# Four streams of two banks for the recurrent chunks, and nested loops of two turns for the experts' width classes

### Which function is being tuned?

```python
    def step(state, inp):
        r_t, w_t, k_t, v_t, av_t, bv_t = inp
        sa = jnp.einsum('bhij,bhj->bhi', state, av_t)
        state = state * w_t[:, :, None, :] + sa[..., :, None] * bv_t[..., None, :] + v_t[..., :, None] * k_t[..., None, :]
        y_t = jnp.einsum('bhij,bhj->bhi', state, r_t)
        return state, y_t
...
    def expert_block(args):
        tok, g, e = args
        u = h_pad[tok] @ w1[e] + b1[e]
        glu = jnp.minimum(u[:, :D_FF], SWIGLU_LIMIT)
        lin = jnp.clip(u[:, D_FF:], -SWIGLU_LIMIT, SWIGLU_LIMIT)
        act = glu * jax.nn.sigmoid(SWIGLU_ALPHA * glu) * (lin + 1.0)
        y = act @ w2[e] + b2[e]
        return y * g[:, None].astype(y.dtype)
```

### What does the change do?

The recurrent stage has four streams, a to d, each two steps behind the one before it, and each takes every fourth tile. A stream has two PSUM banks, in one tensor Z: the scores and maps lie in the lower half of each bank, the transposes and the products of the levels in the upper half. Since they share banks, the score matmuls wait until ScalarE has copied the transposes out, and the first level waits for the masked scores. The output maps take the four quarters of the array in turn, VectorE copies the inner part of the output instead of ScalarE, and the read-out of the state is a step of its own, the 19th.

The loops over a width class are nested: five loops of two turns, each with the test of the class around what it holds, in place of four turns around eight.

```diff
--- before.py
+++ after.py
@@ -633,20 +633,27 @@
             at = pe.alloc_register(tag + "at")
             pe.reg_mov(at, 1)
             pe.reg_mov(width, following)
+            def one(w, N):
+                n = pe.snap(at, min_val=1, max_val=N_EXP - 1)
+
+                def read_next():
+                    pe.reg_load(following, T["turns"][0:1, 0, bass.ds(n + 1, 1)])
+                wide(n, N, read_next)
+                pe.reg_mov(width, following)
+                pe.reg_add(at, at, 1)
+
+            def doubled(w, N, level):
+
+                if level == 0:
+                    one(w, N)
+                    return
+                with pe.Fori(0, 2):
+                    with pe.If_eq(width, w):
+                        doubled(w, N, level - 1)
+                    pe.nop()
+
             for w, N in enumerate(WIDTHS):
-                with pe.Fori(0, 4):
-                    with pe.If_eq(width, w):
-                        with pe.Fori(0, N_EXP // 4):
-                            with pe.If_eq(width, w):
-                                n = pe.snap(at, min_val=1, max_val=N_EXP - 1)
-
-                                def read_next():
-                                    pe.reg_load(following, T["turns"][0:1, 0, bass.ds(n + 1, 1)])
-                                wide(n, N, read_next)
-                                pe.reg_mov(width, following)
-                                pe.reg_add(at, at, 1)
-                            pe.nop()
-                    pe.nop()
+                doubled(w, N, N_EXP.bit_length() - 1)
 
         @block.scalar
         def _(act):
...
         streams = []
-        for x in "ab":
+        for x in "abcd":
...
-                "S": [pb("S0"), pb("S1")], "X": pb("X"), "DD": pb("DD"),
+                "Z": ctx.enter_context(nc.psum_tensor(f"k{p}{x}_Z", [P, 2, BANK], F32)),
                 "q": {n: chain[f"{x}_{n}"] for n in names}})
...
-        K_LV, K_W, K_MAPS, K_STATE, K_OUT = range(3 + 2 * LEVELS, 8 + 2 * LEVELS)
-        STAGES = K_OUT + 1
+        K_LV, K_W, K_MAPS, K_STATE, K_OUT, K_Y = range(3 + 2 * LEVELS, 9 + 2 * LEVELS)
+        STAGES = K_Y + 1
+        WAYS = 4
+
+        LOW, HIGH = slice(2 * P, 3 * P), slice(3 * P, 4 * P)
         ST = F["ST"]
         (BE, KE, V, A, LV) = range(5)
         tiles = [(hh, c) for hh in range(2) for c in range(2)]
-        PER = NT // 2
+
+        def part(Z, bank, half, c, hh):
+
+            return Z[rows(c), bank, half.start + hh * CH:half.start + (hh + 1) * CH]
+
+        PER = NT // WAYS
 
         def schedule(stage_of):
 
-            for step in range(PER * STAGES + LAG):
-                for x in range(2):
+            for step in range(PER * STAGES + LAG * (WAYS - 1)):
+                for x in range(WAYS):
                     at = step - LAG * x
                     if 0 <= at < PER * STAGES:
                         n, k = at // STAGES, at % STAGES
-                        stage_of(streams[x], streams[x]["q"], n, 2 * n + x, k)
+                        stage_of(streams[x], streams[x]["q"], n, WAYS * n + x, k)
...
                 for hh in range(2):
-                    last = nc.tensor.matmul(B["DD"][rows(hh), P + c * CH:P + (c + 1) * CH], F["g"][rows(hh), t, c, :],
+                    last = nc.tensor.matmul(B["Z"][rows(hh), 1 - c, 3 * P:3 * P + CH], F["g"][rows(hh), t, c, :],
                                             ST[rows(hh), 2 * t + c, :], start=True, stop=True)
...
-                        pe.wait_ge(q["in_out"], n)
+                        pe.wait_ge(q["y_out"], n)
                     for j, src in enumerate((F["be"][:, tok], F["ke"][:, tok], F["v"][:, tok], F["ar"][:, 0, tok])):
-                        last = nc.tensor.transpose(B["X"][:, j * P:(j + 1) * P], src, T["ident"][:, :])
+                        last = nc.tensor.transpose(B["Z"][:, j // 2, (2 + j % 2) * P:(3 + j % 2) * P], src, T["ident"][:, :])
...
                 elif k == 1:
 
-                    if n:
-
-                        pe.wait_ge(chain["state_added"], 2 * t - 1)
-                        pe.wait_ge(q["y_out"], n)
+                    pe.wait_ge(q["turned_out"], n + 1)
                     for w, held in enumerate((F["bt"], F["kt"])):
...
-                            pe.wait_ge(q["turned_out"], n + 1)
+                            pe.wait_ge(q["rest_masked"], 2 * n + 1)
...
                             last.then_inc(q["d_done"], 1)
+                        if l == 0:
+                            pe.wait_ge(q["rest_masked"], 2 * n + 2)
...
                 elif k == K_MAPS:
                     pe.wait_ge(q["w_out"], n + 1)
-                    for c in range(2):
-                        half, bank = rows(c), B["S"][c]
-                        for hh in range(2):
-                            nc.tensor.matmul(bank[rows(hh), 0:CH], WZ[half, hh, 0, :], sc[half, hh, 1, :], start=True, stop=True)
-                            nc.tensor.matmul(bank[rows(hh), CH:2 * CH], WZ[half, hh, 0, :], tk[half, hh, BE, :],
-                                             start=True, stop=True)
-                            h = bank[rows(hh), 2 * CH:3 * CH]
-                            nc.tensor.matmul(h, tk[half, hh, BE, :], WZ[half, hh, 1, :], start=True, stop=False)
-                            last = nc.tensor.matmul(h, tk[half, hh, KE, :], tk[half, hh, V, :], start=False, stop=True)
-                        last.then_inc(q["q_done"], 1)
-                    for hh, c in tiles:
-                        o = B["X"][rows(c), 2 * P + hh * CH:2 * P + (hh + 1) * CH]
-                        nc.tensor.matmul(o, sc[rows(c), hh, 1, :], WZ[rows(c), hh, 1, :], start=True, stop=False)
-                        last = nc.tensor.matmul(o, sc[rows(c), hh, 3, :], tk[rows(c), hh, V, :], start=False, stop=True)
-                    last.then_inc(q["in_done"], 1)
+                    for hh in range(2):
+                        for held, streamed, first in ((sc[:, hh, 1, :], WZ[:, hh, 1, :], True), (sc[:, hh, 3, :], tk[:, hh, V, :], False)):
+                            for c in range(2):
+                                nc.tensor.matmul(part(B["Z"], c, LOW, c, hh), held[rows(c)], streamed[rows(c)],
+                                                 start=first, stop=not first)
+
+                    def maps(at, held, streamed, start=True, stop=True):
+                        for hh, c in tiles:
+                            last = nc.tensor.matmul(B["Z"][rows(hh), c, at * CH:(at + 1) * CH], held[rows(c), hh, :],
+                                                    streamed[rows(c), hh, :], start=start, stop=stop)
+                        return last
+
+                    W, Zs = WZ[:, :, 0, :], WZ[:, :, 1, :]
+                    maps(0, W, sc[:, :, 1, :])
+                    maps(1, W, tk[:, :, BE, :])
+                    maps(2, tk[:, :, BE, :], Zs, stop=False)
+                    last = maps(2, tk[:, :, KE, :], tk[:, :, V, :], start=False)
+                    last.then_inc(q["q_done"], 1)
                 elif k == K_STATE:
-                    pe.wait_ge(q["q_out"], 2 * n + 1)
+                    pe.wait_ge(q["q_out"], n + 1)
                     pe.wait_ge(chain["state_added"], 2 * t + 1)
                     step(B, t, 0)
-                else:
-                    pe.wait_ge(q["q_out"], 2 * n + 2)
+                elif k == K_OUT:
                     pe.wait_ge(chain["state_added"], 2 * t + 2)
                     if 2 * t + 1 < NCH - 1:
                         step(B, t, 1)
-                        pe.wait_ge(q["h_added"], 2 * n + 2)
-                    for hh, c in tiles:
-                        last = nc.tensor.matmul(B["S"][hh][rows(c), 3 * CH:4 * CH], F["qt"][rows(hh), t, rows(c)],
-                                                ST[rows(hh), 2 * t + c, :], start=True, stop=True)
+                else:
+                    if 2 * t + 1 < NCH - 1:
+                        pe.wait_ge(chain["state_added"], 2 * t + 3)
+                    for c in range(2):
+                        for hh in range(2):
+                            last = nc.tensor.matmul(B["Z"][rows(c), hh, 3 * CH:4 * CH], F["qt"][rows(hh), t, rows(c)],
+                                                    ST[rows(hh), 2 * t + c, :], start=True, stop=True)
                     last.then_inc(q["y_done"], 1)
...
-                    nc.vector.tensor_tensor(Dt[:, :, :], pair(DD[:, 0:P]), Dt[:, :, :], ALU.add
+                    nc.vector.tensor_tensor(Dt[:, :, :], pair(Z[:, 1, LOW]), Dt[:, :, :], ALU.add
                                             ).then_inc(q["dt_ready"], 1)
                     if l < LEVELS - 1:
                         dve.wait_ge(q["d_ready"], LEVELS * n + l + 2)
                     dve.wait_ge(q["dt_ready"], LEVELS * n + l + 1)
                 elif k == K_MAPS:
+                    dve.wait_ge(q["q_done"], n + 1)
+                    nc.vector.tensor_tensor(pair(F["qt"][:, t, :]), Z[:, :, 0:CH], pair(F["ar"][:, 1, t * P:(t + 1) * P]), ALU.add)
```

(73 more changed lines are left out.)

### Where does the old version spend its time?

One profiled execution on the slowest core, in us unless ns is written; L12 is line 12 of the kernel. 1 busy time (PEld: TensorE's weight loads), 2 busy tenths in 40 slices (PEclk: granted clock), 3 DMA queues, 4 the chain that ended last, 5 costly groups with the idle time before them and its releaser, 6 DMA issues. The chain is left out here.

```text
span 3149.6 us, 66420 instructions
## 1 busy us (share of the span) xinstructions
PE 2813.5 (89%) x26577; PEld 2306.5 (73%) x26578; DVE 1498.5 (48%) x4074; ACT 672.4 (21%) x1457; POOL 297.9 (9%) x473
## 2 busy tenths in 40 slices
PE   6977999888888888895899998999999999999995
PEld 4545545347474747455899998989999999999984
DVE  3424777145757565244455554444444444434321
ACT  2213665122222222121111111111111011101100
POOL 0000000001010101112101110110101101001001
PEclk9987999999998989896999999999999999999997
DMA  5000000100000000715999998998999898878631
GB/s 180 0 3 13 1 1 1 33 21 3 21 3 21 12 11 3 279 54 163 298 337 343 339 337 273 323 289 287 301 292 310 270 294 272 288 245 263 211 107 33
DMA packets 390153, 514.58 MB, mean 163 GB/s; under 512 B 20680, under 2 KB 300904, under 8 KB 389992
## 3 DMA queue, kind: packets, MB, share of 16 engines
q1 hardware_dynamic: 368984, 440.39, 42.3%
q0 software_dynamic: 19568, 67.15, 8.4%
q10 hardware_dynamic: 1440, 4.74, 0.4%
HBM read 471.57 MB, written 40.67 MB: 163 GB/s over the span
## 5 line engine op out<-in xcount | busy, mean ns | idle before, releaser
L531 PE MATMUL x_PU<-x_hT,w 128*64 128x112 f32 (+6 forms) x10496 | 985.9, 279 | 49.5 <-issue 48.4
L531 PEld LDWEIGHTS x_PU<-x_hT,w 128*128 128x128 f32 (+1 forms) x10496 | 971.7, 169 | 64.6 <-issue 55.7
L579 PE MATMUL x_PY<-x_act_T,x_w 128*64 128x112 f32 (+7 forms) x4816 | 508.3, 279 | 0.0
L579 PEld LDWEIGHTS x_PY<-x_act_T,x_w 128*128 128x128 f32 (+1 forms) x4816 | 489.4, 175 | 7.5 <-issue 3.0
L663 ACT ACTIVATE x_sig<-x_glu 128x256 f32<-128x256 f32 x256 | 106.7, 417 | 1314.8 <-DVE x_glu L691 1314.8
L691 DVE TENSOR_SCALAR x_glu<-x_PU,x_bias 128x256 f32<-128x256 f32 x256 | 123.9, 484 | 496.5 <-PE x_PU L531 496.5
L708 DVE TENSOR_SCALAR x_yT<-x_PY,x_bias 128x256 f32<-128x256 f32 x256 | 112.1, 480 | 366.0 <-PE x_PY L579 366.0
L762 POOL DMA_INDIRECT out_rows<-x_ysb,x_idx_out x59 | 95.3, 1615 | 1346.9 <-DVE x_ysb L720 1123.7
L1810 PE MATMUL f_PX<-xnT,f_W 128*128 128x512 f32 x384 | 169.1, 599 | 7.1 <-DMA f_W<-in_w_in 7.0
L1810 PEld LDWEIGHTS f_PX<-xnT,f_W 128*128 128x128 f32 x384 | 73.5, 193 | 99.8 <-issue 93.3
L958 PE MATMUL p_PP<-w_nsa,xnT 128*128 128x512 f32 (+1 forms) x384 | 141.7, 529 | 3.0 <-ACT gates L999 1.5
(11 more groups left out here) (833 smaller groups left out, 3624.2 us busy)
## 6 DMA issues: line engine op xcount, KB each, us to landing
w<-in_moe_w SPq DMA_DIRECT2D x256, 1024.0 KB, 8.5
x_w<-in_moe_w SPq DMA_DIRECT2D x64, 2048.0 KB, 7.8
f_W<-in_w_in SPq DMA_DIRECT2D x12, 512.0 KB
w_nsa<-in_w_in SPq DMA_DIRECT2D x8, 652.0 KB, 14.1
yT<-in_x SPq DMA_DIRECT2D x8, 512.0 KB, 6.5
yT<-in_nsa_cmp_w SPq DMA_DIRECT2D x2, 2048.0 KB, 12.2
wout<-in_w_out SPq DMA_DIRECT2D x8, 512.0 KB, 13.3
x<-in_x ACTq DMA_DIRECT2D x8, 512.0 KB
```

The source lines that it names most:

```text
L531: last = nc.tensor.matmul(PU[rows, c % 4, side, 0:N], w1[c // 2][:, k, side, cols], hT[:, k, 0:N], start=(k == 0), stop=(k == DC - 1))
L579: last = nc.tensor.matmul(PY[rows, pair % 2, c % 2, 0:N], w2[c // 4][:, k, cols], act_T[:, k, 0:N], start=(k == 0), stop=(k == FC - 1))
```

### What were the times without the change?

| what | value |
|---|---|
| median of three runs | 3148.46 us (3148.11 to 3157.32) |
| the profiled execution's own time | 3151.38 us |
| its span | 3149.6 us |
| TensorE matmuls (PE) | 2813.5 us busy, 89% |
| TensorE weight loads (PEld) | 2306.5 us, 73% |
| VectorE (DVE) | 1498.5 us, 48% |
| ScalarE (ACT) | 672.4 us, 21% |
| GpSimd (POOL) | 297.9 us, 9% |

### Faster or slower?

The edit saved 1.3% of the run time.

The kernel after takes 3108.19 us in the median (3104.12 to 3114.46, four runs); before it is 3148.28 us. The ratio is 0.9867 (95% interval 0.9856 to 0.9879). The kernel is faster, clear of the noise, by 40 us where 86 were forecast; that is 1.3%, which by a margin of 2% counts as the same. The time lies outside the range of 3030 to 3095 us.

The account below looks back on a forecast made before the run. It took recurrent stages to be bound by latency between TensorE and ScalarE or VectorE, until four streams make TensorE's work the bound; 3148 less 80 (stages) and 6 (expert loops) gave 3062 us, range 3030 to 3095.

Parts of the forecast that it names:

- latency bound, then filled by other streams: Recurrent chunks: a level took 1.81 us against 1.35 us of matmul groups; two more streams fill it, 20 us less a stage.
- TensorE's own work: Recurrent stage: matmuls of 43 and 11 us and transposes of about 4 us, together 58 us, become the bound.
- the half clock: Recurrent stage: a granted clock of 0.93 means some 13 us at half speed, a further 6 us.
- filling and draining: Recurrent stage: filling and draining four staggered streams adds about 7 us, making 71 us for a stage that took 91.
- turns no longer passed over: Expert loops: about 36 turns that matter become 21, 10 us less.
- deeper loops: Expert loops: deeper nesting on 25 taken turns gives some 4 us back, leaving a net gain of 6 us.
- the price of a turn: Expert loops: each turn passed over ahead of a new class costs 0.7 us, read from gaps of 7.2 and 5.8 us.

### Why was the prediction wrong, though its direction was right?

**The main cause.** Four streams make the recurrent stages shorter: 366.9 us for the four before, 308.5 us after. With the nested loops taken out again the kernel took 3097.8 us, so this half of the change is worth some 50 us. It is the number of streams: with two streams in the new layout the kernel took 3233.4 us, and a stage 110.7 us. The nested loops, the other half, cost 10 us of that: 3108.2 us with them.

**Right: latency bound, then filled by other streams.** The forecast read that one stream's level took 1.81 us while both streams' groups needed 1.35, and that further streams would fill the gap. In the trace after, groups of four streams follow each other at 0.23 us.

**Near, and in part by luck: TensorE's own work.** It was put at 58 us and 6 us for the half clock, 64 us in all. The profile has TensorE busy 64.6 us of the stage. But busy time also holds the run-out of the matmuls, and so is not the work alone: the same 1756 matmuls were busy 78 us in the kernel before, 86.6 us with two streams in the new layout, and 61.4 us with the four streams one step apart in place of two. Where the levels run densely the price holds: from 723 to 729 us 198 matmuls kept TensorE busy 5.59 us, 0.028 us each.

**Wrong: the idle time of a stage, the term that was mis-sized.** The forecast added 7 us for filling and draining, and nothing for the middle. TensorE stands idle 12.7 us: 3.3 at the start, 3.8 at the end, which together are the 7 us, and 5.7 in the middle, 3.8 of them from 729 to 753 us, where the streams turn over to their next tile. A stage is so 77 us and not 71. Against 91.7 us before, that left 14.6 us of saving where 20 were forecast: 58.4 us in four stages for 80, so 22 us of the miss. Moving VectorE's copies off the way of the state, 4.5 us of waits a stage, changed nothing (3110.2 us), as new waits arose further on. Adding VectorE work of 1.5 us to a round at full clock, where a stream turns to its next tile, changed nothing either (165.4 us for four such rounds with and without it); in the levels it cost 0.4 us a round. It is therefore not VectorE's load at the turn. Two explanations are left, and no run tells them apart. One is the latency of the serial steps at the turn of a tile, under a fixed order of streams. The other is the sharing of banks, which the forecast also put at nothing: the waits of the first level for the masked scores are 2.0 of the 5.7 us in the middle, the waits of the score matmuls for the copied transposes 1.2 us at the start, and the kernel before has neither.

**Missed: what a stage hands on.** The 16 matmuls right behind the first stage take 3.54 us, not 1.92: the half clock sets in just before them, where in the kernel before it came only after them. The granted clock of the first 11 us behind that stage is 0.53 and was 0.84; behind the second and third it is 0.69 each. The three stretches between stages grew by 6.8 us together. The Trainium skill, TensorE: Matmul & The Clock Gate, Part 1, says that the throttled state is the default and that activity releases it. The trace agrees: the half clock came while TensorE stood idle for the 1.69 us ahead of these matmuls, and with the matmuls that follow the clock was back at 1.00 from 787.4 us on. That the half clock came earlier because the stage now ends more thinly (TensorE busy 9.64 of the last 13.4 us, where it was 11.8) was not shown: with the inner output copied later it was busy 10.4 of them, and the clock behind was 0.55.

**Wrong: the loops.** The forecast took 6 us off: 10 for turns no longer passed over, and 4 back for deeper loops. In the first part only the price of a turn was near, 0.67 us where 0.7 was forecast: the six gaps ahead of a new class fell from 32.0 to 26.8 us in sum, half of the 10 us. The turns were miscounted. The first expert, which runs ahead of the loops, has width 128 and not 112, so the loops hold 9, 4, 8, 5, 3, 1 and 1 experts, and 43 turns passed over became 22. At 0.67 us that is 14 us. Some 9 us of it went back in these same gaps, about 1.5 us a class, where each new class has three more loops to enter; the forecast put that at nothing. The second part was sized at 0.16 us for each of 25 turns. The gaps ahead of an expert of the same class show 0.45 us for each level that is left and entered again: 0.5, 0.9, 1.4 and 1.8 us at zero to three levels in the class of width 112, where the kernel before had 0.45 to 0.56 except for one of 0.90; in the classes from 136 on 0.23 to 0.29, 0.7 and 1.1 us at zero to two levels, where it had 0.23 to 0.29. That is 7 us for the 24 such gaps. And the gap was not the whole price: three of the four longest gaps in the class of width 112 were followed by a stretch at the half clock, so that an expert took 26.1 to 26.5 us and not 24.75. Against the kernel with the loops put back, the gaps grew by 1.6 us and the matmuls' own time by 8.4. The Trainium skill, Advanced Engine Details and Errata, Control Flow Timing, gives about 108 ns for a compare-and-branch. No run here times a single branch; a level that is left and entered again took 0.45 us, four times as much.

**The sum.** 22 us in the stages, 7 between them and 16 in the loops (6 forecast as a gain, 10 measured as a loss) make 45 us, against a miss of 46. The profiles also differ by 2 to 3 us in stretches that neither part touches, so the sum is no closer than that.

### What carries over to other kernels?

Count streams against latency in the steady part, but take a separate term for each turnover: here the groups in the levels came at the forecast 0.23 us, and the middle of a stage held 5.7 us of idle time that no such count holds. Price a loop by what the engine does at each pass, taken turns and entries too and not just the ones passed over, and ask of each new gap ahead of dense matmuls whether it also costs the full clock: here four of the eleven lengthened gaps did. Look at the clock behind a stage that was changed as well as in it: here it fell from 0.84 to 0.53 behind the first.

### What did the runs show that had not been expected?

- TensorE can lose twice by a short gap: a gap longer by 0.4 to 1.3 us ahead of an expert was followed by 1.4 to 1.7 us of slower matmuls in three cases of four in the class of width 112 (clock 0.94 over the expert), and in one of seven in the wider classes.
- The new layout with two streams is slower than the old one with two by 84 us, and the granted clock of its stages is 0.74, where it was 0.93.
- Streams one step apart beat two steps by 12 us (3096.1 us), even though the state's chain then shows up as 7.3 us of waits in the first stage, and most of the stage's gain is shorter busy time and not shorter idle time.
- 4.5 us of waits removed from a stage came back as other waits, and 1.5 us of work added to a round at the turn of a tile vanished: the list of waits named VectorE, and VectorE's work was not what set the time.
